# A mixture-of-experts stage whose first pass takes its token rows from one-hot products in place of a gather

## The edit

The one-hot matrix of the first pass alone (places 0 to 95 of expert 0 and 0 to 31 of expert 1) is written first, in f32, into `near`. TensorE multiplies the token rows, which are still in `h_rows` on the chip, with it: 24 products give the pass's rows already transposed, in two halves ("first_h", 0 and 1), and ScalarE and VectorE copy them to `h_slotT`. The first pass is neither gathered nor turned. Its row of the table is a product of `near` with the tokens' numbers in f32 (`token_f`), between the two halves.

Pass 1 is the first that is gathered. Its buffer lies in the memory of `h_rows`, so its gather waits for the second half of the products. `turn_h(1)` and the later table move behind the whole of `up(0)`, the turn of the last weights moves into pass 0, and the two transposes of modulation terms move ahead of the products. On VectorE the sort comes ahead of the table, and the gate of pass 0 ahead of the last weights.

The rest of the one-hot matrix moves into the memory of expert 5's down weights, so the load of these waits for the later table and the last weights. Two products are added to `PRODUCTS`, so the passes' banks get numbers by their role (`moe_bank`).

```diff
+NEAR = [(0, 0, 96), (1, 0, 32)]
+REST = [(1, 32, 64), (2, 0, 96), (3, 0, 96)]
...
-            + [("norm", 2 * l + 1), ("slots", l), ("table", l, 0), ("ada_t", HEAD_ADA[l])])
+            + [("norm", 2 * l + 1), ("slots", l), ("first_h", l, 0), ("table", l, 0), ("first_h", l, 1), ("ada_t", HEAD_ADA[l])])
...
         h_slot = carve(2, D)
+        y_slot = carve(2, D)
         h_slotT = carve(2, D)
-        y_slot = carve(2, D)
...
+        chosen = state[:, UP:UP + NT * (PLACES - P) // 2].bitcast(mybir.dt.float16)\
             .rearrange("p (t n) -> p t n", t=NT)
+        near = last_w
...
                 load_half(l, FIXED)
                 load_rest(l, FIXED)
-                load_down(l, FIXED)
...
                     ups(finished(p))
+                    if p == 0:
+                        sp.wait_ge(s_table, l + 1)
+                        sp.wait_ge(s_w8, len(KEPT) * (l + 1))
+                        load_down(l, FIXED)
...
-                if p == TABLES[0][0]:
+                if p == 1:
                     key = ("table", l, 0)
                     pool.wait_ge(taken[bank_of(key)[0]], takes(key))
+                    b, turn = bank_of(("first_h", l, 1))
+                    pool.wait_ge(full[b], turn + 1)
...
-                for p in range(4):
+                for p in range(1, 4):
                     fetch(l, p)
...
-                for p in range(2):
-                    copy_h(l, p)
+                take(act.activation(h_slotT[:, 0, 0:512], product("first_h", l, 0)[:, :], ACT.Identity), "first_h", l, 0)
+                copy_h(l, 1)
                 silus(l, 0)
...
                 step(stt(s_tmp[:, :], ps[:, 0:NT * NE], 1.0, s_top[:, :], ALU.add, ALU.mult))
+                choose_near(l)
                 take(dve.tensor_copy(s_place[:, :], ps[:, 0:NT * NE + NE]), "slots", l)
-                choose(l, 0, three(s_tmp), (0, 4))
+                choose_rest(l)
                 wait_taken("slots", l)
                 dve.wait_ge(s_caps, 2 * NE + 1 + SORTED)
+                sort_experts(l)
                 tokens(l)
-                sort_experts(l)
                 order_experts(l)
                 shares(l)
+                take(dve.tensor_copy(h_slotT[:, 0, 512:D], product("first_h", l, 1)[:, :]), "first_h", l, 1)
...
                 later_places(l)
-                copy_h(l, 0)
+                copy_h(l, 1)
                 later_tokens(l)
+                gate(l, 0)
                 last_weights(l)
-                copy_h(l, 1)
-                gate(l, 0)
-                last_weights_turned(l)
...
-                pe.wait_ge(s_chosen, (1 + len(RUNS)) * l + 1)
-                closed(tokens(opened("table", l, 0), *TABLES[0]), "table", l, 0)
                 ada_turned(HEAD_ADA[l])
+
+                for t in range(NT):
+                    for c in range(2):
+                        emptied(("h_row", l, t, c))
+                pe.wait_ge(s_chosen, CHOICES * l + len(NEAR))
+
+                def first_rows(c):
+
+                    ps = opened("first_h", l, c)
+                    for k in range(4 * c, 4 * c + 4):
+                        for t in range(NT):
+                            mm = pe.matmul(ps[:, k % 4 * P:k % 4 * P + P], h_rows[:, t, k * P:k * P + P], near[:, t, :],
+                                           start=(t == 0), stop=(t == NT - 1))
+                    closed(mm, "first_h", l, c)
+
+                first_rows(0)
+                pe.wait_ge(s_chosen, CHOICES * l + len(NEAR) + len(REST))
+                ps = opened("table", l, 0)
+                for t in range(NT):
+                    pe.matmul(ps[:, 0:1], near[:, t, :], token_f[:, t:t + 1], start=(t == 0), stop=(t == NT - 1))
+                closed(tokens(ps[:, 1:TABLES[0][1]], 1, TABLES[0][1]), "table", l, 0)
+                first_rows(1)
...
-                turn_h(0)
-                pe.wait_ge(s_chosen, (1 + len(RUNS)) * (l + 1))
-                tokens(bank[7], *TABLES[1]).then_inc(s_table, 1)
                 up(0, range(KD // 2))
+                up(0, range(KD // 2, KD))
                 turn_h(1)
-                up(0, range(KD // 2, KD))
-                pe.wait_ge(s_w8, len(KEPT) * (l + 1))
-                for t in range(NT):
-                    tr = pe.transpose(bank[7][:, P + t * P:P + t * P + P], last_w[:, t, :], ident[:, :])
-                tr.then_inc(s_w8t, 1)
+                emptied(("h_row", l, NT - 1, 1))
+                pe.wait_ge(s_chosen, CHOICES * (l + 1))
+                tokens(moe_bank(l, 7), *TABLES[1]).then_inc(s_table, 1)
...
                     if p + 2 < PASSES:
                         turn_h(p + 2)
+                    if p == 0:
+                        pe.wait_ge(s_w8, len(KEPT) * (l + 1))
+                        for t in range(NT):
+                            tr = pe.transpose(moe_bank(l, 7)[:, P + t * P:P + t * P + P], last_w[:, t, :], ident[:, :])
+                        tr.then_inc(s_w8t, 1)
+                        emptied(("ada_t", HEAD_ADA[l]))
```

More of the change, by code:

```diff
@@ L175, in squares_before, with role_of @@
     return q * KD + (NQ + NKV if q > 0 else 0)
+def role_of(l):
+    return bank_of(("first_h", l, 0))[0] - 2
 def residuals(key):
@@ L775, in _ @@
             act.activation(token_h[:, :], token, ACT.Identity, bias=no_token[:, :]).then_inc(s_prefix, 1)
+            act.activation(token_f[:, :], token, ACT.Identity, bias=no_token[:, :]).then_inc(s_prefix, 1)
             act.wait_ge(s_lturn, PAIRS)
@@ L1303, in shares, with choose, choose_near, choose_rest @@
                 dve.wait_ge(s_comb, l + 1)
[L1305 to L1312, removed]
+            def choose(dst, own, first, width):
+                n = own.shape[-1]
+                places = place_no[:, first:first + width].rearrange("p (a b n) -> p a b n", a=1, b=1).to_broadcast([P, NT, n, width])
+                return tt(dst.rearrange("p t (j n) -> p t j n", n=width), places,
+                          own.rearrange("p t (j a) -> p t j a", a=1).to_broadcast([P, NT, n, width]), ALU.is_equal)
+            def choose_near(l):
+                at_ = 0
+                for e, first, width in NEAR:
+                    choose(near[:, :, at_:at_ + width], three(s_tmp)[:, :, e:e + 1], first, width).then_inc(s_chosen, 1)
+                    at_ += width
+            def choose_rest(l):
+                at_ = 0
+                for e, first, width in REST:
+                    choose(chosen[:, :, at_:at_ + width], three(s_tmp)[:, :, e:e + 1], first, width).then_inc(s_chosen, 1)
+                    at_ += width
             def tokens(l):
@@ L1323, in later_tokens @@
                 dve.wait_ge(s_table, l + 1)
-                dve.tensor_scalar(table[:, l, first:last], bank[7][:, 0:last - first], float(NO_TOKEN), None, ALU.add).then_inc(s_later, 1)
+                dve.tensor_scalar(table[:, l, first:last], moe_bank(l, 7)[:, 0:last - first], float(NO_TOKEN), None, ALU.add).then_inc(s_later, 1)
             square = lambda x: x[:, :].rearrange("p (j e) -> p j e", e=SORTED)
@@ L1381, in later_places @@
                 own = s_own[:, :].rearrange("p (t j) -> p t j", t=NT)
-                for run in RUNS:
-                    choose(l, *((run[0], three(s_tmp)) if run[0] < FIXED else (run[0] - FIXED, own)), run)
+                for j, n in RUNS:
+                    first, cap = PLACE_AT[j] - P, CAPS[j]
+                    columns = three(s_tmp)[:, :, j:j + n] if j < FIXED else own[:, :, j - FIXED:j - FIXED + n]
+                    choose(chosen[:, :, first:first + n * cap], columns, 0, cap).then_inc(s_chosen, 1)
             def stored_rows(l):
@@ L1981, in turn_h @@
                     b = p % 2
-                    pe.wait_ge(s_h[b], 16 * (l * len(range(b, PASSES, 2)) + p // 2 + 1))
-                    wait(pe, s_copy0, l * PASSES + p)
+                    pe.wait_ge(s_h[b], 16 * (l * len(range(2 - b, PASSES, 2)) + (p + 1) // 2))
+                    if p == 1:
+                        emptied(("first_h", l, 0))
+                    wait(pe, s_copy0, fetched(l, p - 1))
                     for k in range(4):
-                        tr = pe.transpose(bank[2][:, k * P:k * P + P], h_slot[:, b, k * P:k * P + P], ident[:, :])
+                        tr = pe.transpose(moe_bank(l, 2)[:, k * P:k * P + P], h_slot[:, b, k * P:k * P + P], ident[:, :])
                     tr.then_inc(s_turn0, 1)
-                    wait(pe, s_copy1, l * PASSES + p)
+                    if p == 1:
+                        emptied(("table", l, 0))
+                    wait(pe, s_copy1, fetched(l, p - 1))
                     for k in range(4, 8):
-                        tr = pe.transpose(bank[3][:, (k - 4) * P:(k - 3) * P], h_slot[:, b, k * P:k * P + P], ident[:, :])
+                        tr = pe.transpose(moe_bank(l, 3)[:, (k - 4) * P:(k - 3) * P], h_slot[:, b, k * P:k * P + P], ident[:, :])
                     tr.then_inc(s_turn1, 1)
@@ L2019, in down @@
                                 rows = slice(BLOCK * n, BLOCK * n + BLOCK)
```

(2 more changed lines are left out.)

69 lines of the change are left out of this document (43 added, 26 removed).

## The program it belongs to

```python
scores = jax.nn.sigmoid((t @ router_w).astype(jnp.float32))
sel = scores + router_b.astype(jnp.float32)
grp = sel.reshape(n, N_GROUPS, EXP_PER_GROUP)
gscore = lax.top_k(grp, TOP_K)[0].sum(-1)
g_idx = jnp.argmax(gscore, axis=-1)
sel_g = jnp.take_along_axis(grp, g_idx[:, None, None], axis=1)[:, 0]
_, loc = lax.top_k(sel_g, TOP_K)
e_idx = g_idx[:, None] * EXP_PER_GROUP + loc
wts = jnp.take_along_axis(scores, e_idx, axis=1)
wts = wts / jnp.sum(wts, axis=-1, keepdims=True)
hid = jax.nn.silu(jnp.einsum('td,edf->tef', t, w1)) * jnp.einsum('td,edf->tef', t, w3)
hid = hid * combine[:, :, None]          # combine: the two weights, one-hot over the experts
return jnp.einsum('tef,efd->td', hid, w2)
```

## Where the time went without the edit

| | us |
|---|---|
| median of three runs | 730.26 (727.66 to 730.48) |
| span of the profiled execution, first to last instruction | 724.2 |
| TensorE busy | 647.3 |
| VectorE busy | 313.4 |
| ScalarE busy | 163.1 |
| GpSimd busy | 52.3 |

### One profiled run, no edit

The page is one execution under the profiler, slowest core; times in us unless marked ns, Lnnn a source line. Parts: engine busy times, 40 slices in busy tenths (PEclk is TensorE's granted clock), DMA queues, the critical chain, the costliest instruction groups (busy, mean ns, idle before and its releaser), DMA issues.

```text
span 724.2 us, 11056 instructions
## 1 busy us (share of the span) xinstructions
PE 647.3 (89%) x4493; PEld 330.3 (46%) x4493; DVE 313.4 (43%) x671; ACT 163.1 (23%) x336; POOL 52.3 (7%) x106
## 2 busy tenths in 40 slices
PE   2799999999989857999996889999997489999974
PEld 1465555557755523333332644456654233333342
DVE  3215678375536754122110637820676541221126
ACT  4112000245432241111111430231112311111123
POOL 2000000000000002111112000000000111211130
PEclk9899999999999977999999999999999779999998
DMA  9997454669994368899995793642934588999952
GB/s 318 362 363 306 184 195 183 280 271 423 421 429 194 133 270 305 297 419 418 421 423 221 303 414 147 240 179 113 431 140 179 222 309 298 407 421 421 373 163 88
DMA packets 38821, 211.51 MB, mean 292 GB/s; under 512 B 4952, under 2 KB 15992, under 8 KB 23408
## 3 DMA queue, kind: packets, MB, share of 16 engines
q1 hardware_dynamic: 27792, 182.07, 63.3%
q0 software_dynamic: 7664, 22.00, 8.3%
q10 hardware_dynamic: 3312, 6.70, 2.4%
HBM read 199.62 MB, written 17.45 MB: 300 GB/s over the span
## 4 chain that ended last, share of the span: by engine, by line
PE 69%; DVE 16%; DMA 7%; issue 4%; ACT 3%; POOL 0%; DVEq 0%; ACTq 0%; SPq 0%; POOLq 0%
PE bank L2006 17%; PE bank L1697 16%; PE bank L2020 8%; PE bank L1724 5%; DVE work L1006 5%; PE bank L2101 4%; DVE work L1003 3%; DMA work<-in_ada_w 3%; PE bank L1765 2%; DVE xT L1006 2%; DMA y_slots<-work,y_row 2%; PE bank L1985 1%; DVE state L1003 1%; PE bank L1608 1%; PE bank L1989 1%
## 5 line engine op out<-in xcount | busy, mean ns | idle before, releaser
L1697 PE MATMUL bank<-state,ring 128*128 128x384 f32 x320 | 104.8, 487 | 0.0
L2006 PE MATMUL bank<-ring,work 128*32 128x512 f32 x896 | 103.9, 607 | 0.0
L1697 PE MATMUL bank<-work,ring 128*128 128x384 f32 x256 | 86.1, 497 | 0.3 <-DVE work L1003 0.3
L1697 PEld LDWEIGHTS bank<-state,ring 128*128 128x128 f32 x320 | 60.2, 190 | 41.0 <-issue 0.8
L1697 PEld LDWEIGHTS bank<-work,ring 128*128 128x128 f32 x256 | 48.9, 193 | 34.7 <-issue 2.3
L1467 DVE COPY work<-bank 128x512 f32<-128x512 f32 x18 | 12.4, 691 | 109.1 <-PE bank L1989 109.0
L2006 PEld LDWEIGHTS bank<-ring,work 128*32 128x32 f32 x896 | 28.2, 112 | 61.7 <-issue 61.7
L2020 PE MATMUL bank<-ring,work 128*32 128x512 f32 x448 | 51.0, 595 | 2.2 <-ACT work L877 2.2
L1006 DVE SCALAR_TENSOR_TENSOR work<-ring,csil,work 128x768 f32<-128x768 f32 x56 | 52.5, 1013 | 0.0
L631 POOL DMA_INDIRECT work<-h_all,table x18 | 18.2, 1013 | 439.7 <-DVE table L1317 175.9
L2101 PE MATMUL bank<-ring,state 128*128 128x512 f32 x96 | 41.9, 594 | 2.4 <-ACT state L756 2.4
(11 more groups left out here) (248 smaller groups left out, 773.9 us busy)
## 6 DMA issues: line engine op xcount, KB each, us to landing
ring<-in_moe SPq DMA_DIRECT2D x72, 1024.0 KB, 12.2
ring<-in_ada_w SPq DMA_DIRECT2D x10, 3072.0 KB, 15.0
work<-in_moe SPq DMA_DIRECT2D x12, 1024.0 KB, 9.7
state<-in_moe SPq DMA_DIRECT2D x12, 1024.0 KB, 12.7
ring<-in_ada_w SPq DMA_DIRECT2D x9, 1024.0 KB, 12.4
work<-in_ada_w SPq DMA_DIRECT2D x3, 3072.0 KB, 15.5
ring<-in_gm_in SPq DMA_DIRECT2D x4, 2048.0 KB, 8.1
ring<-in_ev_in SPq DMA_DIRECT2D x2, 3072.0 KB, 11.9
```

The source lines that it names most:

```text
L1697: mm = pe.matmul(ps[:, 0:T], w[:, k, j * P:j * P + P], x[:, k, :], start=(k == 0), stop=(k == KD - 1))
L2006: mm = pe.matmul(bank[p % 2][rows, :], h_slotT[:, p % 2, k * P + BLOCK * n:k * P + BLOCK * n + BLOCK], held(place_of(e))[:, k * 512:k * 51 ...
```

## A guess before measuring

TensorE, busy 89% of the span, was taken as the bound, gains coming from its waits and lower clock. Layer gains of 4.1 and 4.6 us, together 8.7, rounded to 8.5, gave 730.3 - 8.5 = 721.8 us; range 718.4 to 727.0.

## On the chip

Faster: a run takes 0.67% less time than it did.

The changed kernel takes 724.16 us (median of 6 executions, 723.07 to 725.45), the kernel before 729.37 us (6 executions, 726.5 to 730.52, three of them those from which the forecast started). The ratio is 0.9933, with a 95% interval of [0.9912, 0.9955]: a gain of 5.2 us. The forecast was 721.8 us, a gain of 8.5 us. The time lies in the range that was given; the gain is some 60% of what was forecast.

What follows compares the result with a forecast made beforehand.

Steps and rivals of the forecast that it cites:

- first half of the products: First 12 f32 one-hot matmuls at each expert stage's start: 0.23 us each at half clock, 2.76 us.
- its landing: Pass 1's gather, from issue to landing beside expert 5's loads: 7.0 us, taken between 5.1 and 8.6.
- TensorE's wait for it: Ahead of turn 1, TensorE waits for pass 1's gather, landed at 281.6 and wanted at 280.84: 0.8 us.
- first up to first down product: Expert stage: 18.23 us before, less 1.05 for the clock, plus 0.62 later table and 0.8 wait: 18.6 us.
- the price of the products: 24 f32 matmuls per layer: 0.115 us each at full clock from the gMLP stage, taken as 0.23.
- Rival 1: Pass 1's gather shares evenly with the loads, lands after 5.1 us, nothing waits: 720.0 us, early clock 718.8; chance 0.27.
- The sort: VectorE sorts before taking the table: 2.35 us, from 268.65 to 271.0, just covering the table's products.
- Rival 2: Pass 1's gather lands late, after 8.6 us or one more; gains 5.5 to 3.5 us, 725 to 727 us; chance 0.12.
- Rival 3: The weight stream doesn't follow, layer 0's last scatter lands where it did, only layer 1 gains: 725.8 us; chance 0.06.
- Rival 4: Pass 1's gather takes 12.61 us, TensorE stands, turn 1 and next half pass run slow: 737.0 us; chance 0.05.
- Rival 5: Layer 1's first pass did not wait for its gather; if later one-hots still end last, only layer 0 gains: 726.2; chance 0.05.
- Around the span: Time outside the profiled span, 730.26 - 724.2 = 6.1 us, left as it is.

Runs made afterwards that it cites:

- both additions: Changed kernel with pass 1 gathered into the second y buffer and 16 identity products per layer ahead of the one-hot products: 716.18 us, 0.9831 of the kernel before.
- the order alone: Kernel before, first pass still gathered and turned, with only the change's order of TensorE and VectorE work from the first up products on: 724.08 us, ratio 0.9937.
- a third of the products: Changed kernel with only the first of three token tiles multiplied, 8 products instead of 24 per layer: 720.56 us, 0.99 of the kernel before.
- warm clock: Changed kernel with 16 products of the identity with itself per layer ahead of the one-hot products: 718.94 us, 0.9853 of the kernel before.
- free buffer: Changed kernel with pass 1 gathered into the second y buffer, so its gather need not wait for the products: 719.42 us, 0.9857 of the kernel before.
- warm end: Ten identity products behind each layer's last down products: on the changed kernel 723.7 us, on both additions 715.94 us.

## Looking back

### Why the prediction was right, and where it was wrong

The forecast had 25.9 us from s_tmp to the first down product (266.43 to 292.3). The changed kernel took 28.62 and 28.18. Step by step, forecast and measured, layer 0 and layer 1:

| step | forecast | layer 0 | layer 1 |
|---|---|---|---|
| s_tmp to the first new product | 0.9 | 1.12 | 1.13 |
| first half of the products | 2.76 | 5.46 | 4.31 |
| table | 0.9 | 0.73 | 0.71 |
| second half | 2.76 | 2.80 | 2.80 |
| issue of the gather behind it | 0.9 | 0.94 | 0.85 |
| its landing | 7.0 | 7.03 | 7.90 |
| TensorE's wait for it | 0.8 | 1.03 | 1.80 |
| first up to first down product | 18.6 | 18.50 | 19.23 |

**The step that failed is the price of the products.** "48 in 5.52 us at full clock, 0.115 each" took the count of the trace for the count of matmuls. One f32 matmul is listed as two instructions: the code issues 12 in a half (4 blocks by 3 token tiles) and the trace has x24. So a matmul costs 0.23 us at 2.4 GHz (2.80 / 12) and 0.455 at 1.2 GHz (5.46 / 12), twice what I took at each clock. The rows shown had the clue: a half pass of up products, 4 tiles by 4 blocks of 32 places, is 16 matmuls in the code, and stands as x32; "32 matmuls each" in the account of the kernel before is the same slip. The first half missed by 2.70 and 1.55 us. The second came out at its forecast by luck, because two errors met: twice the instructions, at twice the clock that I had assumed. With the table, the products started the first up product 2.65 and 1.47 us late, 4.1 of the 5.1 us that the two stages lack. The rest is the later start (0.2 in each) and layer 1's longer wait for the gather, which leaves 19.23 where 18.6 were forecast.

**The gather was sized right**: issue, landing and wait are near the forecast in layer 0, and the landing is 0.9 us over in layer 1; two loads of expert 5 were issued ahead of it, the first by 1.6 us in layer 0. With the loads held back it took 4.5 us, so they are what made it 7. Rival 1, in which it shares the engines evenly by bytes and lands after 5.1, is out. The Trainium skill, "DMA: Bandwidth & Descriptors", Queues, rings and completion order, has an engine drain a whole packet of one queue before it turns to the next; so turns are shared by packets, and the rival, which the prediction drew from this rule, shared by bytes. On the changed kernel's page the gathers' and scatters' queue has 21.24 MB in 7376 packets (2.9 KB each), the loads' queue 182.07 MB in 27792 (6.6 KB). A half MB that gets 2.9 of 9.5 parts needs 1.7 MB moved, 4.5 us at the 379 GB/s of 276 to 283; alone, at the 423 of the earlier trace rows, it needs 1.2 of its 4.5 us. That makes an estimate of 4.5 - 1.2 + 4.5 = 7.8 us by the Trainium skill's rule, if the packets that the profile counts are those of the rule and the gather's are of the mean size; the trace is not far from it with its 7.03 and 7.90. It was worked out behind the result, and no run here tells it from another uneven share.

**Right in kind:** from the first new product to the first down product nothing of VectorE ends a wait of TensorE any more, neither the later one-hots nor the copies; the half passes run at 2.4 GHz; the last scatter follows, by 1.3 us. The sort did not cover the table's products: VectorE waited 3.01 and 1.83 us, and expert 5's loads left 9.5 us behind s_tmp (274.50) instead of 7.0 (273.4 on the scale of the forecast); that follows from the same error.

**Rivals.** Rival 2's time was the nearest (725 to 727, measured 724.16), but for another reason: its late gather was not the cause. So it was luck that the time lies in the range: the upper end of the range was set by that gather and not by a higher price of the products. Rival 3 fell: with both additions layer 0's stage is 5.0 us shorter than in the first profile of before, and its last scatter lands 4.9 us nearer to s_tmp (119.3 us behind it, against 124.2), so the stream of weights follows. Rival 4 showed only in one experiment. Rival 5 did not come about, since layer 1 gains 2.31 us, but its reason was right: in layer 1 the first pass doesn't wait for its gather. The 2.64 us that the order alone gives there come from moving the later table, and the waits for VectorE ahead of it, behind the up products, without any of the new products. I had put the whole gain down to the products' earlier end.

**Around the span** lie 1.8 us, not 6.1: the difference of a median and another execution's span is no measure of it. With three more executions the median of before was also 0.9 us lower (729.37). Neither moved the forecast gain; the result, 2.4 us above the forecast, is 3.3 us of missing gain less this 0.9.

### What to carry to other kernels

Before a count in a profile is multiplied by a price, count the same line's operations in the code: an f32 matmul is two instructions here. Work that is put right behind a pause of TensorE is to be priced at the clock that the rows show behind that pause (here 5.46 us in place of 2.80), and a few idle products in the pause can be worth as much as the change itself (5.2 us here), if no wait behind them lets the clock fall again. When a gather is replaced, ask which reordering comes with the change, and try that alone.

### What the runs showed that I had not expected

- Less work ran at a lower clock: with a third of the products the granted clock was 0.50 up to 276 and 0.79 from 276 to 278, where the changed kernel had 1.00 from 272 on.
- A wait of 1.31 us ahead of the turn was followed by a half pass at the lower clock (5.34 us, layer 0 of the warm clock), while one of 1.80 us was not (3.62 us, layer 1 of the changed kernel). The length of the last wait alone does not tell which.
- A gather issued about 1 us ahead of two 1 MB loads landed in 4.7 and 4.1 us (free buffer), but with the same lead in 7.0 in layer 1 of both additions, and in 4.2 there with the warm end added; why is open.
- The two additions save 3.0 and 3.2 us of the two stages alone and 6.9 together; in the medians 4.7, 5.2 and 8.0. The remaining 1.7, 2.0 and 1.1 us are not seen in the stages of these traces. In all three the last sum takes 5.40 us and not 7.09, which would be 1.7 us; but the warm end brought the same back and did not move the median, so where the rest lies is open.
